# V projected last, its four weight chunks kept on chip for the state product

## The diff under test

V moves to the end of the projections (r0 to r3 come before v0 to v3), and its chunks are no longer in the stream a second time: S0 and S1 read the four slots that the projections v0 to v3 used, which are released by S0 and S1 and no longer by the projection. The stream has 92 chunks in place of 96. All five hand-made sequences (sp, loads, pe, act, dve) are new. The levels item, and now mult too, wait until the last use of h by a projection, found as a maximum and no longer as the last item of a list. The number of matmuls is unchanged.

```diff
-PROJ = ["sk", "sv", "sq0", "sq1", "sq2", "sq3", "k0", "k1", "q0", "q1", "v0", "v1", "v2", "v3", "r0", "r1", "r2", "r3"]
-CHUNKS = PROJ + ["v0", "v1", "v2", "v3"] + [f"out{m}" for m in range(KD)] + ["gate0", "up0"]
+PROJ = ["sk", "sv", "sq0", "sq1", "sq2", "sq3", "k0", "k1", "q0", "q1", "r0", "r1", "r2", "r3", "v0", "v1", "v2", "v3"]
+CHUNKS = PROJ + [f"out{m}" for m in range(KD)] + ["gate0", "up0"]
 for c in range(NF - 3):
     CHUNKS += [f"gate{c + 1}", f"up{c + 1}", f"down{c}"]
 for c in (NF - 2, NF - 1):
     CHUNKS += [f"gate{c}", f"up{c}"]
 CHUNKS += [f"down{c}" for c in range(NF - 3, NF)]
-V_AGAIN = len(PROJ)
-AT = {n: i for i, n in enumerate(CHUNKS)} | {n: PROJ.index(n) for n in PROJ}
-
-SLOTS, LATE = 4, V_AGAIN + 4
+AT = {n: i for i, n in enumerate(CHUNKS)}
+
+SLOTS, LATE = 4, len(PROJ)
...
 ORDER = {
     "sp": """
-        wkl0 own0 w_0 own1 w_1 w_2 wkl1 wlow w_3 wkl2 window wkl3 w_4 w_5 w_6 masks w_7
+        wkl0 own0 w_0 own1 w_1 wkl1 w_2 wkl2 wkl3 w_3 wlow w_4 w_5 window masks w_6 w_7
     """.split(),
     "loads": """
-        params consts w2 pos cols0b cols0a cols1 rows1 rows0
+        w2 params pos consts cols0b cols0a rows1 cols1 rows0
     """.split(),
     "pe": """
-        rstd sk sv sq0 rope_sk Ka_0 Kb_0 svT2 rope_sq0 Ka_1 lowT_0 sq1 pre_0 Kb_1 rope_sq1 sq2 lowT_1 cum_0 low
-        rope_sq2 pre_1 KXb_0 KXc_0 KXa_0 KXd_0 Ka_2 sq3 cum_1 Kb_2 rope_sq3 KXc_1 KXa_1 score1_0 KXb_1 lowT_2 KXd_1
-        k0 pre_2 Ka_3 Kb_3 k1 cum_2 lowT_3 q1 pre_3 KXb_2 KXa_2 KXc_2 KXd_2 q0 cum_3 score0 Ka_4 svT0 Kb_4 KXb_3
-        KXa_3 lowT_4 KXc_3 pre_4 KXd_3 Ka_5 Kb_5 cum_4 v0 v1 KXc_4 lowT_5 KXb_4 score1_1 KXa_4 pre_5 KXd_4 gk Ka_6
-        Kb_6 v2 rcol cum_5 v3 KXb_5 KXc_5 lowT_6 KXa_5 svT1 pre_6 KXd_5 vA r0 Ka_7 Kb_7 cum_6 r1 KXa_6 lowT_7 KXc_6
-        pre_7 KXb_6 KXd_6 vB r2 Ka_8 cum_7 Kb_8 r3 lowT_8 KXc_7 turn0 pre_8 KXa_7 KXb_7 pv0 KXd_7 turn11 cum_8 Ka_9
-        Kb_9 KXc_8 KXb_8 turn10 KXa_8 KXd_8 lowT_9 pre_9 span0 Ka_10 Kb_10 cum_9 pv1 lowT_10 KXc_9 pre_10 KXa_9
-        KXb_9 score2_0 KXd_9 Ka_11 cum_10 score2_1 Kb_11 KXc_10 span1 KXb_10 lowT_11 KXa_10 pre_11 span2 KXd_10
-        Ka_12 span3 cum_11 Kb_12 span4 KXa_11 KXb_11 KXc_11 lowT_12 turn20 KXd_11 pre_12 vC Ka_13 span5 Kb_13
-        turn21 cum_12 lowT_13 span6 pre_13 KXa_12 KXb_12 span7 KXc_12 cum_13 KXd_12 span8 KXb_13 KXa_13 KXc_13
-        KXd_13 pv2 S0 S1 intra0 intra1
+        rstd sk sv Ka_0 sq0 Kb_0 svT2 Ka_1 svT0 lowT_0 Kb_1 pre_0 sq1 sq2 lowT_1 cum_0 low pre_1 KXa_0 rope_sq1
+        KXb_0 KXc_0 rope_sq0 KXd_0 rope_sk sq3 cum_1 Ka_2 Kb_2 KXc_1 score1_0 KXb_1 KXa_1 lowT_2 KXd_1 pre_2
+        rope_sq2 k0 Ka_3 rcol Kb_3 cum_2 rope_sq3 k1 KXa_2 KXc_2 lowT_3 KXb_2 pre_3 KXd_2 q0 Ka_4 cum_3 Kb_4
+        score0 q1 KXa_3 lowT_4 KXc_3 KXb_3 pre_4 KXd_3 r0 r1 cum_4 Ka_5 svT1 Kb_5 score1_1 lowT_5 KXb_4 pre_5
+        KXa_4 KXc_4 gk KXd_4 Ka_6 Kb_6 r2 cum_5 r3 lowT_6 KXc_5 KXa_5 pre_6 KXb_5 KXd_5 Ka_7 v0 Kb_7 cum_6 v1
+        lowT_7 KXc_6 pre_7 KXa_6 KXb_6 KXd_6 v2 cum_7 v3 Ka_8 Kb_8 KXc_7 lowT_8 vA pre_8 KXb_7 KXa_7 KXd_7
+        turn11 cum_8 Ka_9 Kb_9 KXc_8 KXb_8 turn10 lowT_9 KXa_8 pre_9 KXd_8 Ka_10 span0 cum_9 Kb_10 turn0 pv1
+        KXc_9 lowT_10 KXb_9 pre_10 KXa_9 KXd_9 score2_0 Ka_11 cum_10 score2_1 Kb_11 KXa_10 vB pv0 KXc_10 KXb_10
+        lowT_11 KXd_10 pre_11 span1 Ka_12 span2 cum_11 span3 Kb_12 span4 KXa_11 KXb_11 KXc_11 KXd_11 lowT_12
+        pre_12 turn20 Ka_13 span5 Kb_13 cum_12 turn21 lowT_13 vC pre_13 KXa_12 KXc_12 KXb_12 span6 cum_13 KXd_12
+        span7 KXc_13 KXa_13 span8 KXb_13 KXd_13 pv2 S0 S1 intra0 intra1
     """.split(),
     "act": """
...
+        h0 w_0 square0 wkl0 square1 h1 w_1 sine wkl1 cols_0 rstd cols_1 w_2 wkl2 sk wkl3 w2 rows_0 w_3 gate_w
+        w_4 Kb_0 sq0 svT2 lowT_0 svT0 rows_1 pre_0 Kb_1 ghi_0 sq1 sq2 cum_0 lowT_1 w_5 w_6 pre_1 w_7 ghi_1
...
+        Kb_10 lowT_10 pv1 turn0 pre_10 ghi_10 levels2 cum_10 rows_11 cols_12 Kb_11 lowT_11 vB pv0 pre_11 ghi_11
+        exp2 cum_11 cols_13 rows_12 Kb_12 levels3 lowT_12 pre_12 turn20 ghi_12 rows_13 cum_12 Kb_13 turn21
+        lowT_13 pre_13 vC ghi_13 cum_13 sums pv2 S0 w_18 S1 w_19 w_20
     "dve": """
...
+        w_16 norm0 Kb_7 cum_6 cols_8 w_17 pre_7 rows_7 glo_7 norm1 cum_7 levels0 levels1 Kb_8 rows_8 levels2
+        pre_8 cols_9 glo_8 cum_8 mult Kb_9 cols_10 times0 pre_9 rows_9 glo_9 span0 cum_9 times1 rows_10 Kb_10
+        cols_11 levels3 pre_10 score2_0 glo_10 cum_10 score2_1 Kb_11 rows_11 cols_12 pre_11 span1 glo_11 span2
+        times2 span3 cum_11 cols_13 span4 Kb_12 norm2 times3 pre_12 glo_12 span5 rows_12 Kb_13 cum_12 rows_13
+        pre_13 glo_13 span6 cum_13 span7 span8 sums w_18 w_19 w_20
     """.split(),
 }
@@ -306,7 +305,7 @@
         both_parts = sb(f"w_split{SLOTS + u}", [P, 2, D], F32R, more_at + u * 2 * D * 4)[0]
         w_parts.append((both_parts[:, 1, :], both_parts[:, 0, :]))
 
-    ring = [*range(SLOTS, SLOTS + early), *range(SLOTS), *range(SLOTS + early, SLOTS + MORE)]
+    ring = [*range(SLOTS, SLOTS + early), *((LATE + s) % SLOTS for s in range(SLOTS)), *range(SLOTS + early, SLOTS + MORE)]
 
     def slot(n):
 
@@ -372,17 +371,28 @@
             found += [next((x for x in reversed(steps[:n]) if b in banks(x)), None)]
         return sorted({x for x in found if x})
 
+    FILL = {item: n + 1 for n, item in enumerate(steps)}
+
     def filled(item):
 
-        return sem("filled"), steps.index(item) + 1
+        return sem("filled"), FILL[item]
+
+    def h_used():
+
+        return sem("filled"), max(FILL[item] for item in PROJ + ["low"])
 
     def frees(item):
         return "dve" if item.startswith(("rstd", "low", "rope", "span", "gk", "score")) or item in SCALED else "act"
 
+    TURN = {}
+    for engine in ("act", "dve"):
+        for item in ORDER[engine]:
+            if item in BANK and frees(item) == engine:
+                TURN[item] = 1 + sum(frees(x) == engine for x in TURN)
+
     def freed_by(item):
 
-        mine = [x for x in ORDER[frees(item)] if x in steps and frees(x) == frees(item)]
-        return sem("freed_" + frees(item)), mine.index(item) + 1
+        return sem("freed_" + frees(item)), TURN[item]
 
     def all_freed(engine):
 
@@ -392,10 +402,10 @@
 
         name = CHUNKS[n]
         kind = name.rstrip("0123456789")
-        if n < V_AGAIN:
+        if kind == "v":
+            return sem("S"), int(name[1]) // 2 + 1
+        if n < LATE:
             return filled(name)
-        if n < LATE:
-            return sem("S"), (n - V_AGAIN) // 2 + 1
         return sem({"out": "out_mm", "gate": "gate_mm", "up": "up_mm", "down": "down_mm"}[kind]), int(name[len(kind):]) + 1
 
     def bank(item):
@@ -763,7 +773,7 @@
 
                 if item in ("S0", "S1"):
                     pair = int(item[1])
-                    n = V_AGAIN + 2 * pair
+                    n = AT[f"v{2 * pair}"]
                     pe.wait_ge(sem("w_lo"), n + 2)
                     s0 = slot(n)
                     dst = (a_ps, r_ps)[pair][:, 0:2 * DV]
@@ -1405,9 +1415,7 @@
                     n = int(item[6:])
                     if n == 0:
 
-                        for x in PROJ:
-                            dve.wait_ge(*filled(x))
-                        dve.wait_ge(*filled("low"))
+                        dve.wait_ge(*h_used())
                     for l in (2 * n, 2 * n + 1):
                         w = SPANS[l]
                         b4 = bm[:].rearrange("p (n a w) -> p n a w", a=2, w=w)
```

More of the change, by code:

```diff
@@ L143 @@
+        KXc_9 lowT_10 KXb_9 pre_10 KXa_9 KXd_9 score2_0 Ka_11 cum_10 score2_1 Kb_11 KXa_10 vB pv0 KXc_10 KXb_10
+        lowT_11 KXd_10 pre_11 span1 Ka_12 span2 cum_11 span3 Kb_12 span4 KXa_11 KXb_11 KXc_11 KXd_11 lowT_12
+        pre_12 turn20 Ka_13 span5 Kb_13 cum_12 turn21 lowT_13 vC pre_13 KXa_12 KXc_12 KXb_12 span6 cum_13 KXd_12
+        span7 KXc_13 KXa_13 span8 KXb_13 KXd_13 pv2 S0 S1 intra0 intra1
     """.split(),
     "act": """
-        h0 w2 wkl0 square0 w_0 square1 h1 cols_0 w_1 cols_1 w_2 sine rstd sk rows_0 wkl1 wkl2 sq0 wkl3 w_3 w_4 Kb_0
@@ new lines @@
+        w_4 Kb_0 sq0 svT2 lowT_0 svT0 rows_1 pre_0 Kb_1 ghi_0 sq1 sq2 cum_0 lowT_1 w_5 w_6 pre_1 w_7 ghi_1
+        cols_2 cum_1 sq3 rows_2 Kb_2 w_8 cols_3 lowT_2 pre_2 ghi_2 rows_3 rcol Kb_3 cols_4 cum_2 lowb w_9 lowT_3
+        w_10 pre_3 ghi_3 w_11 cum_3 rows_4 Kb_4 w_12 cols_5 lowT_4 pre_4 ghi_4 rows_5 cum_4 exp0 cols_6 svT1
+        Kb_5 w_13 lowT_5 w_14 pre_5 gk w_15 ghi_5 rows_6 cum_5 Kb_6 cols_7 lowT_6 exp1 w_16 pre_6 ghi_6 rows_7
+        Kb_7 cum_6 w_17 v0 cols_8 lowT_7 pre_7 v1 ghi_7 silu cum_7 rows_8 diff cols_9 v2 Kb_8 v3 lowT_8 pre_8 vA
@@ L155 @@
+        ghi_8 turn11 cum_8 levels0 rows_9 Kb_9 cols_10 lowT_9 turn10 pre_9 ghi_9 levels1 cum_9 rows_10 cols_11
+        Kb_10 lowT_10 pv1 turn0 pre_10 ghi_10 levels2 cum_10 rows_11 cols_12 Kb_11 lowT_11 vB pv0 pre_11 ghi_11
+        exp2 cum_11 cols_13 rows_12 Kb_12 levels3 lowT_12 pre_12 turn20 ghi_12 rows_13 cum_12 Kb_13 turn21
+        lowT_13 pre_13 vC ghi_13 cum_13 sums pv2 S0 w_18 S1 w_19 w_20
```

(7 more changed lines are left out.)

## What the kernel has to compute

```python
h = rms_norm(x, norm1_w)
g_q, g_k, g_v, g_r, g_low, s_q, s_k, s_v = split(h @ w_in)
gk = log_sigmoid(g_low @ gk_w2 + gk_b) / 16
# GLA, chunks of 64: b = cumsum(gk)
o     = (q * exp(b)) @ state + intra(q, k, v, b)
state = exp(b_last) * state + (k * exp(b_last - b)).T @ v
o_gla = rms_norm(o, norm_w) * silu(g_r)
x = x + concat(o_gla, o_swa) @ w_out
x = x + (silu(gate) * up) @ w_down        # gate, up: causal width-3 convolution of rms_norm(x) @ w_up
out = rms_norm(x, final_norm_w)
```

## The kernel as it stood

| what | before |
| --- | --- |
| median of 3 runs | 461.57 us |
| profiled execution, span of its slowest core | 461.9 us (cores 450.8 to 461.9) |
| PE (TensorE matmul) busy | 429.7 us, 93% |
| DVE (VectorE) busy | 347.1 us, 75% |
| ACT (ScalarE) busy | 282.6 us, 61% |
| weight chunks loaded and split | 96 |
| DMA | 71.44 MB, mean 155 GB/s |
| chain that ended last | PE 71%, DVE 10%, DMA 8%, ACT 6%, issue 3% |

### Its profile

The page is one execution under the profiler, slowest core; times in us unless marked ns, Lnnn a source line. Parts: engine busy times, 40 slices in busy tenths (PEclk is TensorE's granted clock), DMA queues, the critical chain, the costliest instruction groups (busy, mean ns, idle before and its releaser), DMA issues.

```text
span 461.9 us, 8214 instructions; the slowest of 8 cores (450.8 to 461.9 us)
## 1 busy us (share of the span) xinstructions
PE 429.7 (93%) x3146; PEld 397.5 (86%) x3146; DVE 347.1 (75%) x636; ACT 282.6 (61%) x505; POOL 52.4 (11%) x91
## 2 busy tenths in 40 slices
PE   0699999998999998989989999999999999999994
PEld 0399999998999977879868999999999999999993
DVE  0998876857678898885475878978878778778783
ACT  2886656566858878861563766655555555555544
POOL 4013021220211322210000400000000000000001
PEclk9999999998999989997989999999999999999999
DMA  8975256643355222210582745555555655555102
GB/s 217 312 228 171 87 140 179 181 143 133 96 180 181 93 92 93 92 45 2 154 302 72 295 142 185 186 185 184 192 184 183 192 186 185 187 184 183 47 0 91
DMA packets 20006, 71.44 MB, mean 155 GB/s; under 512 B 2275, under 2 KB 2419, under 8 KB 19968
## 3 DMA queue, kind: packets, MB, share of 16 engines
q1 hardware_dynamic: 15408, 54.84, 37.3%
q0 software_dynamic: 4416, 15.82, 10.9%
q10 hardware_dynamic: 144, 0.26, 0.2%
HBM read 69.86 MB, written 1.05 MB: 154 GB/s over the span
## 4 chain that ended last, share of the span: by engine, by line
PE 71%; DVE 10%; DMA 8%; ACT 6%; issue 3%; POOL 1%; SPq 0%; DVEq 0%; ACTq 0%; POOLq 0%
PE kx_ps L550 7%; PE kx_ps L552 7%; PE kx_ps L551 7%; PE own_ps L550 7%; PE own_ps L552 7%; PE own_ps L551 7%; DMA x_rows_raw<-in_x_rows 4%; PE a_ps L550 4%; PE a_ps L551 4%; PE a_ps L552 4%; PE r_ps L550 3%; PE r_ps L552 3%; PE r_ps L551 3%; DMA consts<-in_consts 2%; DMA w_raw<-in_stream 2%
## 5 line engine op out<-in xcount | busy, mean ns | idle before, releaser
L1231 DVE TENSOR_TENSOR w_split<-w_raw,w_split 128x1024 fp32r<-128x1024 f32 x96 | 116.9, 1218 | 10.5 <-ACT w_split L928 10.1
L928 ACT ACTIVATE w_split<-w_raw 128x1024 fp32r<-128x1024 f32 x96 | 100.0, 1046 | 8.5 <-DMA w_raw<-in_stream 8.4
L550 PE MATMUL own_ps<-h_hi,w_split 128*128 128x258 f32 (+1 forms) x320 | 92.2, 288 | 0.3 <-DVE h_lo L1347 0.3
L552 PE MATMUL own_ps<-h_hi,w_split 128*128 128x258 f32 (+1 forms) x320 | 91.2, 285 | 0.0
L551 PE MATMUL own_ps<-h_lo,w_split 128*128 128x258 f32 (+1 forms) x320 | 91.2, 285 | 0.0
L550 PEld LDWEIGHTS own_ps<-h_hi,w_split 128*128 128x128 f32 x320 | 60.4, 189 | 1.4 <-DVE h_lo L1347 0.6
L551 PEld LDWEIGHTS own_ps<-h_lo,w_split 128*128 128x128 f32 x320 | 60.4, 189 | 0.6
L552 PEld LDWEIGHTS own_ps<-h_hi,w_split 128*128 128x128 f32 x320 | 60.2, 188 | 0.0
L550 PE MATMUL kx_ps<-kd_hi,x_rows_hi 128*128 128x256 f32 x112 | 34.6, 309 | 1.4 <-DVE kd_lo L1298 1.4
L1176 ACT ACTIVATE conv_gate<-gate_scaled,params 128x256 f32<-128x256 f32 x22 | 13.2, 602 | 36.0 <-DVE gate_scaled L1626 36.0
L551 PE MATMUL kx_ps<-w_split,gated_hi 128*128 128x512 f32 x88 | 34.8, 395 | 0.0
(11 more groups left out here) (390 smaller groups left out, 1141.2 us busy)
## 6 DMA issues: line engine op xcount, KB each, us to landing
w_raw<-in_stream SPq DMA_DIRECT2D x96, 512.0 KB, 3.5
x_rows_raw<-in_x_rows POOLq DMA_DIRECT2D x14, 512.0 KB, 4.8
x_cols_raw<-in_x_cols POOLq DMA_DIRECT2D x13, 512.0 KB, 5.6
x_own<-in_x_own SPq DMA_DIRECT2D x2, 768.0 KB, 10.3
wkl_raw<-in_wkl SPq DMA_DIRECT2D x4, 272.0 KB, 21.5
x_cols_raw<-in_x_cols POOLq DMA_DIRECT2D x2, 256.0 KB, 13.1
masks_in<-in_masks SPq DMA_DIRECT2D x1, 512.0 KB, 6.1
final_norm<-in_final_norm_w POOLq DMA_DIRECT2D x1, 512.0 KB, 5.4
```

The costliest lines, as they stand in the source:

```text
L550: pe.matmul(dst, lhs[0], rhs[0], start=first, stop=False, skip_group_check=check)
L552: return pe.matmul(dst, lhs[1], rhs[0], start=False, stop=last, skip_group_check=check)
L928: act.activation(w_parts[slot(n)][0], w_raws[slot(n)][:], ACT.Copy).then_inc(sem("w_hi"), 1)
L1231: dve.tensor_tensor(lo, w_raws[slot(n)][:], hi.bitcast(F32), ALU.subtract).then_inc(sem("w_lo"), 1)
```

## Timing with the edit

New time over old: 0.9952, so close to no change.

The kernel after took 458.55 us in the median of 13 runs (457.36 to 461.55), the kernel before 460.78 us beside it. The ratio is 0.9952, with a 95% interval of 0.9931 to 0.9972: 2.2 us faster, a small difference clear of noise.

What follows compares the result with a forecast made beforehand. TensorE was taken to bound the kernel almost everywhere, so only its stalls count: 461.6 us less 2 of idle time and 1.3 of clock, plus 0.5 for V's copies, about 458.8 us, between 454.5 and 463.5.

Steps and rivals of the forecast that it cites:

- The step that the removed splits give back idle time of TensorE (2 us): From 160 to 206 us, where about half the removed splits fell, 2 us of TensorE's 4.7 us idle time returns.
- The gain in that stretch was forecast at some 3 us: Late prefix, before S0: 2 us of TensorE idle time back, plus 1 to 1.5 us from a higher granted clock.
- 1 to 1.5 us were forecast: Clock below full speed from 160 us and after 206 us costs 5.0 us; a fifth to a third may return.
- The step that the first wait stays at 15.3 us: At the start, TensorE's long wait for the square of the core's own tokens stays, 15.3 us.
- The step that V's copies in the last third give back 0.5 us: Last third of the prefix: V's copies and transposes fall where both helpers are busiest, losing perhaps 0.5 us.
- The four loads as such cost nothing, as forecast: The four removed chunk loads lay where DMA engines were a quarter busy; dropping their reads gives nothing.
- The rival named, misplaced items of 1 to 2 us that add up to 466 us: New sequences: three more TensorE waits for low parts or gate transposes, plus a clock step; slower by over 1%: 0.14.

## Afterwards

### Why the total was right, and which of its terms were not

The forecast was 458.8 us, within 1% of the kernel before, and 458.55 us was measured. The total is right, partly by luck: two misses of opposite sign met in it. The middle of the kernel gained more than was forecast, and the start, which was taken to stay as it was, took that back.

**The main cause of the gain is the new sequences, and the missing second split adds to it only in them.** With the new sequences, the old order of first loads, and V still loaded and split twice, the kernel took 0.9945 of the time before (0.9912 to 0.9978), about 2.5 us less. Taking the second load and split out of that one brought it to 0.9902, about 2.0 us more. The new order of the first loads then took 2.1 to 2.3 us back (0.9902 and 0.9906 against 0.9952). In the old sequences, leaving out the second load and split alone gave nothing: ratio 1.001 (0.9979 to 1.004). The three steps lead from the kernel before to the one after, so their sum says nothing more than the total; each of the first two rests on ratios whose intervals are about 0.35% to either side, so by the times alone each is good to some 2 us only. The eight cores' spans, averaged over the executions, vary less (standard errors 0.1 to 0.4 us):

| kernel | mean span of the eight cores, us | mean granted clock |
| --- | --- | --- |
| before, in two series | 454.3, 453.9 | 0.992 |
| before, second load and split left out | 454.2 | 0.992 |
| new sequences, second splits, old first loads | 451.1 | 0.996 |
| new sequences alone, old first loads, in two series | 450.2, 449.6 | 0.996 |
| after: new sequences alone, new first loads | 452.1 | 0.996 |
| after, but with second splits, one of them misplaced | 454.3 | 0.993 |
| before, new first loads | 458.5 | 0.989 |

Within the second series the new sequences are worth 2.9 us and the missing second splits 1.5 us; the new first loads cost 1.9 to 2.5 us. The "new sequences" are a bundle: V's place, the order of the other lists and what levels and mult wait for. Which of them gives the 2.9 us was not tested. One part is seen in the traces: with the old list of first loads TensorE's first product began at 13.9 to 14.1 us in the median core of the three kernels with the new sequences, and at 15.25 us before.

**The step that the removed splits give back idle time of TensorE (2 us) failed as it was reasoned.** It took half of the removed 4.9 us of VectorE as lying where TensorE stalls. With the splits alone taken away the stretch from TensorE's first projection to the state product S0 was 193.6 us against 194.3, and the kernel no faster. What the splits cost depended on the order they stood in. With the splits put back into the new order, one of them and the long item mult ahead of such an item, TensorE waited 1.9 us there, where it waits 0.8 us behind mult alone, and the stretch was 191.4 us in place of 188.7. With the splits moved behind such items that long wait was gone, and they still cost about 1.5 us, 1.0 us of it in short waits on all cores.

**The gain in that stretch was forecast at some 3 us and came out larger.** Between the two profiles it is 5.6 us: TensorE's waits between 26 and 212 us fell from 6.95 us to 4.2 us in the median core, 2.75 us, near the 2 us that were forecast, and the mean granted clock of the median core rose from 0.9895 to 0.997, which would be 0.0075 x 455 = 3.4 us. But the profile before was slower than that kernel mostly is. Over the executions (35 and 13) the median core's clock rose from 0.9926 to 0.9968, about 1.9 us, where 1 to 1.5 us were forecast. The mean span of the profile before is 1.4 us above that of its executions, and that of the profile after 0.3 us below; if this lies in the stretch, its gain is nearer 4 us (an estimate from these spans). TensorE's clock has two levels, 1.2 and 2.4 GHz, and a granted clock between them is a mean: from 160 to 185 us core 4 had 0.93, with TensorE idle 2.4 of 25 us, in the kernel before, and 1.00, idle 0.3 of 25 us, in the one after. The Trainium skill, "TensorE: Matmul & The Clock Gate", Part 1, says that activity releases the throttle and idleness brings it back; the traces agree in direction.

**The step that the first wait stays at 15.3 us failed, and it gave back 2.1 to 2.3 us.** The list of first loads on the GpSimd queue had moved the constants from the second to the fourth place, behind w2, the parameters and the positions (50, 100.5 and 192 KB). TensorE's first product needs a block of ones from them. Five of eight cores waited for the constants, up to 19.1 us, where the kernel before began at 14.8 to 15.6 us on all. The diff showed this list; the forecast read only the lists of the compute engines. With the old list put back the kernel took 456.01 us in place of 458.55, and the new list in the kernel before made that one 464.72 us in place of 460.62. The 260.5 KB of constants landed 11.1 to 15.8 us after their issue, and 9.1 to 10.3 us after it before. The Trainium skill, "DMA: Bandwidth & Descriptors", Queues, rings and completion order, says that each DMA engine goes round between the queues it has work for; no run here shows the turns themselves. Why three cores had the constants by 11.5 us and the other five only at 12.9 us or later stays open.

**The step that V's copies in the last third give back 0.5 us was not seen.** No wait of TensorE for v_A, v_B or v_C stands among its waits after the change. No run moved V alone, so the term as such has no measured size.

**The four loads as such cost nothing, as forecast:** the old kernel without them moved 69.34 MB in place of 71.44 and was no faster.

**The rival named, misplaced items of 1 to 2 us that add up to 466 us, did not come.** Its price for one such item, 1 to 2 us, fits: the misplaced split made one wait 1.1 us longer.

### What to carry to other kernels

Work removed from an engine that does not bound the kernel is worth what it delayed, not its busy time (here nothing in one order and 1.5 us in another): look at what stands behind it in that engine's order, and whether the bounding engine waits for that. Read a change of order list by list, that of the first loads too: here 260.5 KB that the first product needs, moved two places back, cost 1.9 to 2.5 us of the mean core, no less than the 1.5 us that all the removed work was worth. When one number moves little, compare stretches across all cores, for here a shorter middle hid behind a later start. And set a profile beside the spans of the other executions before you take a size from it: the one of the kernel before was 1.4 us longer than their mean and showed nearly twice the gain in clock.

### What the runs showed of the hardware

Of the cores 0 and 1, 2 and 3, 4 and 5, 6 and 7, it was in all eight profiles, and for all four pairs, the one that reached S0 later that took longer from there to the end: 237.2 to 238.7 us for the earlier core, 238.0 to 243.1 us for the later one. In the kernel after this was 2.8 to 4.5 us, at a distance of 1.9 to 5.7 us between the two. The output weights are loaded in just that stretch. Windows of core 5 (the earlier one) and of core 4 in the kernel after, whose last column is what they load in GB/s:

```profile
core 5: us, PE busy (x) PEld busy (x) DVE busy (x) ACT busy (x) POOL busy (x), PEclk, DMA share, GB/s
...
218.00:221.00 3.00, 3.00 (x18) 2.56 (x17) 2.02 (x2) 2.10 (x4) 0.00 (x0) 1.00 1.01 408
...
224.00:227.00 3.00, 3.00 (x23) 2.24 (x22) 3.00 (x7) 1.93 (x6) 0.00 (x0) 1.00 0.98 283
```

```profile
core 4: us, PE busy (x) PEld busy (x) DVE busy (x) ACT busy (x) POOL busy (x), PEclk, DMA share, GB/s
...
218.00:221.00 3.00, 3.00 (x27) 3.00 (x27) 0.00 (x0) 0.54 (x2) 0.00 (x0) 1.00 0.52 188
...
224.00:227.00 3.00, 2.64 (x17) 1.95 (x16) 1.53 (x2) 1.47 (x2) 0.00 (x0) 1.00 0.97 303
227.00:230.00 3.00, 0.94 (x6) 0.56 (x8) 2.32 (x3) 2.98 (x7) 0.00 (x0) 0.94 1.02 335
230.00:233.00 3.00, 3.00 (x15) 2.18 (x13) 3.00 (x7) 1.76 (x4) 0.00 (x0) 0.50 1.04 320
```

Core 5 loads at 408 GB/s while core 4 begins, and at 283 GB/s once both are at it; together they move 408 + 188 = 596 and 283 + 303 = 586 GB/s (each trace counts from its own core's first instruction, so the windows, and which core of a pair is the later, match only roughly). ScalarE of core 4 waits 5.0 us for the weights between 214 and 231 us, that of core 5 2.5 us; TensorE of core 4 then stands 2.1 of 3 us, and its next window runs at half clock. The Trainium skill, "HBM Reference", Specifications (TRN2), says that the two cores of a domain share its bandwidth, about 716 GB/s; core 5's fall from 408 to 283 GB/s agrees with sharing, but both sums here are lower, 596 and 586 GB/s. That this sharing makes the whole of the later core's loss was not tested by a run.
